# Layer norm's sums one group later, two first banks waited for singly, three of the last stores on another queue

## What was changed

The two sum matmuls move from behind group 1's a_b to behind group 2's a_h, and VectorE's variance step moves with them. The channel mixer's first bank waits for all evictions of w_o but the last, and its second bank for the last. The embedding's first matmuls wait for the evictions of "fg" and "fu", and each of its first "pp" banks, and the sum in bank 7, for the "fd" eviction that concerns it. Three of the last six stores are issued by ScalarE and no longer by SyncE.

```diff
@@ tensor_program
             if j == 0:
                 e.wait_ge(gv_dve, 32)
                 conv_b(7)
+            if j == 2:
+                e.wait_ge(ab_dve, 4)
+                sums()
             e.wait_ge(*loaded(("ac", j)))
...
-            if j == 1:
-                e.wait_ge(ab_dve, 4)
-                sums()
...
-        e.wait_ge(o_dve, 32)
+        e.wait_ge(o_dve, 31)
         e.wait_ge(yb_dve, 32)
...
+                    if i == 1:
+                        e.wait_ge(o_dve, 32)
                     if i >= 2:
                         e.wait_ge(fg_dve, i - 1)
...
-        e.wait_ge(fd_dve, 32 * len(BLOCKS))
+        e.wait_ge(fg_dve, 2 * NF)
+        e.wait_ge(fu_dve, 2 * NF)
         g = 0
...
+                if g < 3:
+                    e.wait_ge(fd_dve, 32 * len(BLOCKS) - 3 + g)
                 if g >= 3:
                     e.wait_ge(p_h, g - 2)
...
                 if g == 1:
 
+                    e.wait_ge(fd_dve, 32 * len(BLOCKS))
                     e.wait_ge(d_acc, 32)
@@ scalar_program, at its end
+        e.wait_ge(y_pool, 1)
+        e.dma_start(out=out_d[:, 12:14, q0:q0 + qn], in_=hT[:, 12:14, q0:q0 + qn]).then_inc(d_out, 16)
+        e.wait_ge(y_out, 19)
+        e.dma_start(out=out_d[:, 8:10, q0:q0 + qn], in_=hT[:, 8:10, q0:q0 + qn]).then_inc(d_out, 16)
+        e.wait_ge(y_pool, 2)
+        e.dma_start(out=out_d[:, 14:16, q0:q0 + qn], in_=hT[:, 14:16, q0:q0 + qn]).then_inc(d_out, 16)
@@ vector_program
+            if j == 2:
+                e.wait_ge(l_msq, 1)
+                e.scalar_tensor_tensor(out=lvar, in0=bank[7][:, 0:TQ], scalar=1.0 / CW, in1=lvar, op0=ALU.mult,
+                                       op1=ALU.subtract).then_inc(l_var, 1)
...
             conv_a(j)
-            if j == 1:
-                e.wait_ge(l_msq, 1)
-                e.scalar_tensor_tensor(out=lvar, in0=bank[7][:, 0:TQ], scalar=1.0 / CW, in1=lvar, op0=ALU.mult,
-                                       op1=ALU.subtract).then_inc(l_var, 1)
@@ sync_program, at its end
-        e.wait_ge(y_pool, 1)
-        out(12, 2, 2)
-        e.wait_ge(y_out, 19)
-        out(8, 2, 2)
-        e.wait_ge(y_pool, 2)
-        out(14, 2, 2)
         e.wait_ge(y_out, 20)
         out(10, 2, 2)
```

## The program it belongs to

```python
n = rmsnorm(h, g_mix)
a_h, a_b, a_c, glu_v, glu_g, gate_a, gate_b = split(n @ w_in)       # 1024 x 5, 2048 x 2
y_a = (a_b * causal_dwconv3(a_c * a_h)) @ w_out_a
u = (glu_v + bv) * sigmoid(glu_g + bg)
v = silu(layernorm(causal_dwconv31(u) + b))
y_b = v @ w_pw_b + b_pw
h = h + (sigmoid(gate_a) * y_a + sigmoid(gate_b) * y_b) @ w_o
n2 = rmsnorm(h, g_ffn)
h = h + (silu(n2 @ w_gate) * (n2 @ w_up)) @ w_down                  # inner width 5632
n3 = rmsnorm(h, g_ple)
h = h + sigmoid(n3 @ w_ple_gate) * (p @ w_ple_proj)                 # p: 256 wide
return rmsnorm(h, g_final)
```

## Baseline

| | us or share |
|---|---|
| median of 3 runs (lowest, highest) | 1862.65 (1862.15, 1863.97) |
| profiled execution, its own time | 1861.68 |
| its span, slowest core (all cores) | 1860.2 (1855.8 to 1860.2) |
| granted TensorE clock, every core | 0.996 of full |
| TensorE busy | 1824.9 us, 98% |
| VectorE / ScalarE / GpSimd busy | 34% / 19% / 29% |
| chain that ended last | TensorE 94%, transfers 2%, VectorE 1% |

### One profiled run, no edit

The page is one execution under the profiler, slowest core; times in us unless marked ns, Lnnn a source line. Parts: engine busy times, 40 slices in busy tenths (PEclk is TensorE's granted clock), DMA queues, the critical chain, the costliest instruction groups (busy, mean ns, idle before and its releaser), DMA issues.

```text
span 1860.2 us, 26182 instructions; the slowest of 8 cores (1855.8 to 1860.2 us)
## 1 busy us (share of the span) xinstructions
PE 1824.9 (98%) x9574; PEld 947.6 (51%) x9574; DVE 637.7 (34%) x979; ACT 351.9 (19%) x610; POOL 535.2 (29%) x564
## 2 busy tenths in 40 slices
PE   7999999999999999999999999999999999999997
PEld 5788656544444444444444444444444444444566
DVE  4422355522222222135213321322232132224786
ACT  4523002211111113320000000000000000026555
POOL 1487512112211224432221122112102211237333
PEclk9999999999999999999999999999999999999999
DMA  8754544523444349776245333533533453430513
GB/s 202 149 98 79 88 74 94 94 69 68 78 84 89 68 76 197 147 126 118 52 86 96 64 73 68 100 60 68 102 69 57 88 93 50 87 69 12 92 69 114
DMA packets 60397, 165.81 MB, mean 89 GB/s; under 512 B 8944, under 2 KB 23408, under 8 KB 60272
## 3 DMA queue, kind: packets, MB, share of 16 engines
q0 software_dynamic: 36720, 133.71, 41.7%
q1 hardware_dynamic: 23552, 30.42, 5.5%
HBM read 285.14 MB, written 8.39 MB: 158 GB/s over the span
## 4 chain that ended last, share of the span: by engine, by line
PE 94%; DMA 2%; DVE 1%; SPq 1%; issue 1%; ACT 0%; POOL 0%; POOLq 0%; DVEq 0%; ACTq 0%
PE bank L400 64%; PE bank L623 16%; PE bank L604 6%; PE bank L676 5%; PE bank L437 2%; DMA big<-x_ph 2%; SPq L1424 1%; DMA big<-wflat 1%; DVE big L1349 0%; SPq L1413 0%; DVE big L1134 0%; DVE bank L1340 0%; DVE bank L1354 0%; ACT big L1077 0%; DVE big L1138 0%
## 5 line engine op out<-in xcount | busy, mean ns | idle before, releaser
L400 PE MATMUL bank<-big 128*128 128x512 bf16 (+4 forms) x6292 | 1240.9, 357 | 4.0 <-DVE big L1256 1.2
L400 PEld LDWEIGHTS bank<-big 128*128 128x128 bf16 x6292 | 618.3, 98 | 602.5 <-issue 6.4
L623 PE MATMUL bank<-big 128*128 128x512 bf16 x1408 | 318.2, 379 | 1.3 <-DVE big L1306 1.3
L733 POOL DMA_DIRECT2D big<-wflat x253 | 139.6, 558 | 366.7 <-PE bank L400 305.5
L842 POOL TENSOR_TENSOR big<-big 128x512 f32<-128x512 f32 x88 | 111.2, 1264 | 446.7 <-ACT big L1045 446.7
L623 PEld LDWEIGHTS bank<-big 128*128 128x128 bf16 x1408 | 137.7, 98 | 167.6 <-issue 1.7
L1045 ACT ACTIVATE big<-big 128x512 f32<-128x512 f32 x88 | 55.4, 630 | 785.7 <-DVE big L1319 785.6
L1331 DVE TENSOR_TENSOR big<-big,bank 128x512 f32<-128x512 f32 x192 | 132.0, 688 | 169.1 <-PE bank L400 168.9
L1322 DVE TENSOR_TENSOR big<-bank,big 128x512 bf16<-128x512 f32 x88 | 60.9, 692 | 242.9 <-PE bank L400 232.3
L1319 DVE TENSOR_TENSOR big<-bank,big 128x512 f32<-128x512 f32 x88 | 60.8, 691 | 233.3 <-PE bank L623 233.1
L676 PE MATMUL bank<-big 128*128 128x384 bf16 (+1 forms) x768 | 119.0, 308 | 1.2 <-DVE big L1331 1.2
(11 more groups left out here) (117 smaller groups left out, 809.7 us busy)
## 6 DMA issues: line engine op xcount, KB each, us to landing
big<-wflat POOLq DMA_DIRECT2D x254, 512.0 KB, 7.5
big<-x_ph SPq DMA_DIRECT2D x16, 528.0 KB, 13.8
big<-x_res SPq DMA_DIRECT2D x16, 512.0 KB, 5.3
out<-big SPq DMA_DIRECT2D x8, 768.0 KB, 3.7
big<-big SPq DMA_DIRECT2D x128, 16.5 KB, 3.7
big<-big SPq DMA_DIRECT2D x128, 16.0 KB, 3.0
out<-big SPq DMA_DIRECT2D x2, 512.0 KB, 3.2
out<-big SPq DMA_DIRECT2D x4, 256.0 KB, 3.5
```

Source lines behind the costliest of these rows:

```text
L400: r = e.matmul(out, lhsT=l, rhs=rh, start=(i == 0), stop=(i == n - 1))
L623: r = e.matmul(bank[tt][:, :], lhsT=w[:, kc, :], rhs=hg(kc)[:, half[tt]], start=(kc == 0), stop=(kc == 15))
L733: e.dma_start(out=slots[SLOT_OF[i]], in_=w_d[:, i * SLOT:(i + 1) * SLOT]).then_inc(d_w[SLOT_OF[i]], 16)
```

## Measured

Change in run time: -0.23%.

| | before | after |
|---|---|---|
| median of 20 runs each, side by side | 1862.99 us | 1858.52 us |
| ratio, 95% interval | | 0.9977 (0.9971 to 0.9984) |
| span, slowest core, of the profiled execution | 1860.2 us | 1856.1 us |
| that execution's own time | 1861.68 us | 1857.69 us |

The change makes the kernel faster by 0.23%, about 4.3 us (3.0 to 5.4 by the interval). The ratio leaves out runs in which a die was disturbed, the medians do not.

What follows compares the result with a forecast made beforehand. TensorE, busy 98% of the span, was taken to bound the three middle places, SyncE's six store issues the end. 3.7 - 0.3 + 0.9 = 4.3 us off 1862.65 gave about 1858.4 us, range 1857.2 to 1861.0.

Steps and rivals of the forecast that it cites:

- TensorE's three waits: TensorE's idle at mixer A's layer norm sums, the channel mixer's first bank and the embedding: all go, 1.2 + 1.3 + 1.2 = 3.7 us.
- The 0.3 us taken off: Behind the channel mixer's first bank: the norm's sum matmul may come too early for its GpSimd addition, costing 0.3 us.
- The 0.9 us for the stores: At the kernel's end: with three stores on ScalarE the last issue begins 1.2 us earlier, counted as 0.9 us gained.
- a slow start of ScalarE's queue: At the end: ScalarE's stores land some 8 us later, about 1867 us; strongest way to slower, which by over 0.2% had 0.06.

## Review

### Why the time came out as forecast, though its terms did not

The time fell from 1862.99 to 1858.52 us, ratio 0.9977 (0.9971 to 0.9984); 1858.4 had been forecast. The main cause is that TensorE, busy 98% of the time, no longer waits in three places, and every one of them was on the path that sets the end. With these three alone changed, and the stores left where they were, the work from mixer A's first eviction to VectorE's last product took 1661.10 us against 1665.23 before and 1660.92 with the whole change (means of the eight cores).

**That TensorE's three waits would all go: right.** The forecast was 1.2 us for the layer norm's sums, 1.3 us at the channel mixer's first bank, 1.2 us at the embedding's. None is in the trace after. By stage, mixer A became 1.51 us shorter, the passage from w_o to the channel mixer 1.43 and that from the channel mixer to the embedding 1.33; all stages between them stayed within 0.05 us. Nothing turned into a new wait.

**The size of that term: too small.** The forecast took the idle times as listed, 3.7 us; they were worth 4.3. In an unbroken stream a matmul starts 0.16 us before the record of the one before it ends; behind a wait it starts that much and the idle time later (1.27 + 0.16 at the channel mixer). The Trainium skill's page "TensorE: Matmul & The Clock Gate", Part 2, describes such an overlap: the draining of one matmul overlaps the filling of the next, and only an isolated one cannot hide it. This trace agrees, with records that overlap by 0.16 to 0.17 us in the stream. The profile models the ends of matmuls, but the stages, read from VectorE's starts, gave back 1.43 and 1.33 us where 1.26 and 1.15 us of waiting were listed. Mixer A gave back 1.51 us for 1.23 listed; its time differs by up to 1 us from core to core, so the excess there is not shown to be the same 0.16.

**The 0.3 us taken off: wrong, it was nothing.** The fear was that the norm's sum matmul behind the mixer's first bank would now come ahead of the GpSimd addition it needs, which does not move up with TensorE. After the change that matmul starts at 803.10, exactly 3.45 us, one bank of 16 matmuls, behind the first bank's start at 799.65. It waited for nothing. The reason was sound, though: its second half starts only 0.55 us behind the addition that it needs, and 1.97 us behind it in the kernel before. By these rows, a gain some 0.6 us larger at that place would have met this wait (an estimate).

**The 0.9 us for the stores: wrong, it was nothing.** The step that failed was to take the end as bound by the issues: six on SyncE in 5.00 us, read as 0.83 us each (in the trace one issue takes between 0.37 and 1.19), so that three on another queue would begin their last 1.2 us sooner. The issue did begin sooner, right after its data, but on all eight cores the time from VectorE's last three products to the end of the span stayed at 8.0 us (8.01 before, 8.03 after, 8.03 with the stores alone moved, 8.00 with the waits alone removed). The engines that carry the stores were busy at a share of 1.0 and 328 to 353 GB/s for over five of these microseconds, before as well as after, so the last store, though issued sooner, landed no sooner. The long issues (SyncE's first took 0.37 us, its fourth 1.19, ScalarE's third 1.27) did not set the end: with 512 KB of the first two stores left out, ScalarE's third took 0.43 us, and the end shrank by 1.08 us. The Trainium skill's page "DMA: Bandwidth & Descriptors", section "Issuing engines are not separate DMA queues", states the rule: transfers from all issuing engines end on the same 16 transfer engines, and a second issuer saves only issuing time. This case's trace agrees, with an end of 8.01 us with one issuer and 8.03 with two.

**So the forecast was met by offsetting errors**: 3.7 - 0.3 + 0.9 = 4.3 had been added up, 4.3 + 0 + 0 was measured. The waits were put 0.6 us too low and 0.3 us was taken off for nothing, and together these make up for the 0.9 us too much for the stores; that the forecast was met to 0.1 us is luck. The rival, a slow start of ScalarE's queue, for whose 8 us no row had been given, did not show: its first store took 0.42 us to issue and landed 3.9 us after its start, against 0.52 and 3.7 us for the same store on SyncE before.

What stays open: none of the three waits was put back singly. Their shares are read from the stages of the traces, which are apart from one another. No run tells whether the 328 to 353 GB/s are the transfer engines' own limit or that of the memory behind them. What makes a single issue long is not settled either: in the trace after, SyncE's three issues took 0.37 us each, though four stores were on their way when the third began.

```profile
L1453 SPq DMA_DIRECT2D out<-big x3: 372/372/373, 1848.3 to 1850.6; - x3
```

This row gives an issue's shortest, median and longest time in ns, and the starts of the first and the last.

### What to carry to other kernels

Where one engine is busy 98% of the span, list its own waits. Here each was nearly pure gain, and two moves removed them: a step that waits was put behind work that does not need its result, and a wait for several banks was split, so that the first bank no longer waits for another bank's eviction. Count a little more than the listed idle time, here some 0.16 us for a break in the matmul stream. Before moving stores to a second queue, read the busy share of the transfer engines in that stretch: at 1.0, as here, an earlier issue gained nothing and fewer bytes did, and the long issues were no sign that issuing was the limit.

### What the runs showed of the hardware

- A store's issue took 0.37 us on SyncE and 0.42 us on ScalarE for the first of the last stores that each issued, and up to 1.19 and 1.27 us behind other stores still on their way; with 512 KB less ahead of it the 1.27 became 0.43. Stores on their way do not always lengthen an issue: SyncE's third took 0.37 us with four of them ahead, when three of the six stores had moved to ScalarE.
- The last stores, of 256 positions in float32 (1 KB a row), kept the slowest core's transfer engines busy at a share of 1.0 and 328 to 353 GB/s, whether one queue issued them or two.
- A break in the matmul stream cost 0.16 to 0.17 us beyond the idle time that the trace lists, at the channel mixer and at the embedding.
